# Layer 0 experts of a hybrid diffusion step: 176 tokens dense in float32, 80 tokens by gathered rows, and modulation products in column groups

### Which function is being tuned?

```python
mp = jnp.split(jax.nn.silu(c_ctx) @ w_mod[li] + b_mod[li], 6, axis=-1)   # 1024 -> 6144
...
def blk(xb):                                       # 128 tokens
    ...
    top_s, pos = lax.top_k(cand, PEER_TOPK)
    idx = jnp.take_along_axis(cidx, pos, axis=-1)  # (token, head, 16) of 16384
    g = jax.nn.softmax(top_s, axis=-1).astype(xb.dtype)
    act = jax.nn.gelu(jnp.einsum('thkd,td->thk', u_tab[idx], xb))
    return jnp.einsum('thk,thkd->td', g * act, v_tab[idx])
```

### What does the change do?

Tokens 0 to 175 stay dense, tokens 176 to 255 go by gathered rows. Nothing of the computation is dropped.

**Dense part.** The split parts of `u`, `v`, the tokens and the activations go. A step is 8 float32 products of 176 columns for `u` and 8 for `v`, straight from the ring; for `v` the table is now the weight and the activations move, so the sum comes out transposed (features on partitions). 22 groups instead of 32 make `wd` for 16 steps; `ohA` is computed once and kept.

**Gathered part.** 80 tokens with 128 experts each are 10240 rows of each table, done as 80 items of 128 rows. Two products with a 0/1 table (`spreads`) put the picks of several tokens onto 128 partitions. For each item POOL issues an indirect DMA of 128 rows of 4 KB from `u` and one from `v`, into three buffers each; DVE takes the dot products, ACT the GELU, DVE the weighted sum into two accumulators. About two items go with three steps. Behind the loop the transposed sum is turned, and both parts meet in PSUM.

**Modulation.** `adaln_row` has 32 equal weight columns instead of one, and writes the four partial sums of its 8 products to four groups of 32 PSUM partitions; `adaln_columns` sums the four with a column of ones at 0, 32, 64 and 96. DVE's part in the first four jobs goes to PE. Two of the four `mod0c` jobs now follow `mod0b`; the two others are called `mod0d` and stay. A slot of `ASIDE` is handed back when the whole row is done.

```diff
-NG = T // BUILD
-PER_STEP = NG // SLICE
+DENSE = 176
+PICKS = SIDES // 2 * TOPK
+SETS = [(2, 192), (8, 176)]
+ROWSETS = [PICKS // _e for _e, _t in SETS]
+ITEMS = sum(ROWSETS)
+GBUFS = 3
+NG = DENSE // BUILD
...
+def step_groups(n):
+    if n >= P - SLICE:
+        return []
+    return list(range(NG + NG * n // SLICE, NG + NG * (n + 1) // SLICE))
+def items_until(n):
+    return min(ITEMS, max(0, ITEMS * n // (P - 6)))
```

On SP's queue, when a slot is free, and on POOL:

```diff
-                    sp.wait_ge(s("aside_used"), ASIDE.index(BEFORE[j]) + 1)
+                    stage, n = MOD_AT[BEFORE[j]]
+                    bank_full(sp, stage, row_group(stage, n))
+                elif BEFORE[j] in UV:
...
+                        sp.wait_ge(s("v_done"), 2 * (BEFORE[j] - UV[0]) + 2)
...
+            for n in range(2):
+                bank_full(pool, "mod0d", row_group("mod0d", n))
+            nc.gpsimd.memset(scan_mem[1][0], 0.0).then_inc(s("scan_zeroed1"), 1)
             pool.wait_ge(s("dir_done"), 1)
...
+            for i in range(ITEMS):
+                for name, bufs, rows, used in (("s_u_landed", s_u, "u_rows0", "s_dotted"),
+                                               ("s_v_landed", s_v, "v_rows0", "s_added")):
+                    if i >= GBUFS:
+                        pool.wait_ge(s(used), i - GBUFS + 1)
+                    pool.indirect_dma_start(bufs[i % GBUFS], None, io[rows],
```

On PE, `adaln_row` and the two products of a step:

```diff
-                for k in range(KD):
-                    ins = mm(b[0:1, :], condT[:, k:k + 1], w[:, k, :], start=k == 0, stop=k == KD - 1)
+                for half in range(2):
+                    for j in range(4):
+                        k = 4 * half + j
+                        ins = mm(b[32 * j:32 * j + 32, :], condB[:, k, :], w[:, k, :], start=half == 0, stop=half == 1)
...
+            def u_product(n, groups):
+                u = table(n)[0]
+                for k in range(KD):
+                    ins = mm(psum[:, HBANK[n % 2], 0:DENSE], u[:, k * P:(k + 1) * P], hT[:, k, 0:DENSE],
...
+            def v_product(n, groups):
+                v = table(n)[1]
+                pe.wait_ge(s("g_made"), n + 1)
+                for c in range(KD):
+                    ins = mm(psum[:, c // 2, DENSE * (c % 2):DENSE * (c % 2 + 1)], v[:, c * P:(c + 1) * P], gw[:, n % 2, :],
```

On DVE, in step `n`, around the product with `wd`:

```diff
+            def dot(i):
+                dve.wait_ge(s("s_u_landed%d" % (i % GBUFS)), 16 * (i // GBUFS + 1))
+                V.scalar_tensor_tensor(s_u[i % GBUFS], s_u[i % GBUFS], 1.0, s_x[which(i)], ALU.mult, ALU.mult,
...
+                for i in range(items_until(n - 1), items_until(n)):
+                    weighted_rows(i)
                 dve.wait_ge(s("gelu_done"), n + 1)
...
+                for i in range(items_until(n), items_until(n + 1)):
+                    dot(i)
```

More of the change, by code:

```diff
@@ L83 @@
 MOD_JOB = {_name: _j for (_name, _l), _j in JOB.items() if _name in MODS}
+MOD_AT = {MOD_JOB[_name] + _n: (_name, _n) for _name in MODS for _n in range(MODS[_name][2])}
 SCRATCH = [JOB["scratch", 0] + _n for _n in range(2)]
@@ L89 @@
 SLOT_OF, BEFORE, LANDING, TURN = [], [], [], []
+UV = [JOB["uv", 0] + _n for _n in range(UVJOBS)]
 _turns = 0
 for _j in range(N_JOBS):
[L92 removed]
+    TURN.append(_j - len([_i for _i in ASIDE + UV if _i < _j]))
     if _j in ASIDE:
@@ L933, in _ @@
             key_products(SIDES - 1)
+            pe.wait_ge(s("hrep_ready"), 1)
+            for n in range(2):
+                for h in range(2):
+                    b = bank_free(pe, "xrow", 2 * n + h)
+                    for k in range(4):
+                        ins = nc.tensor.transpose(b[:, k * P:(k + 1) * P], hrep[n][:, 4 * h + k, :], ident[:])
+                    full(ins, 2 * n + h)
             adaln_jobs("mod1b")
@@ L943, in _ @@
                 full(ins, t)
+            pe.wait_ge(s("spreads_in"), 16)
+            for n, g in enumerate(GROUPS["spread0"]):
+                b = bank_free(pe, "spread0", g)
+                full(mm(b[:, 0:3 * PICKS], to_rows[n], picking[0].pick.rearrange("p n c -> p (n c)"),
+                        start=True, stop=True), g)
             for g in range(4, 8):
@@ L1000, in _ @@
             for n in range(P):
-                build = n < P - SLICE
-                g = NG + PER_STEP * n
-                pe.wait_ge(s("u_lo"), n + 1)
+                groups = step_groups(n)
+                if n % 2 == 0:
+                    landed(pe, UV[n // 2])
                 at_least(pe, "gelu_done", n - 1)
-                for k in range(KD):
-                    ins = products(psum[:, HBANK[n % 2], 0:T], [us[:, n % 2, a, k * P:(k + 1) * P] for a in range(2)],
-                                   [xs[:, b, k, :] for b in range(2)], k == 0, k == KD - 1)
-                    if k == KD // 2 - 1 and build:
-                        group(g)
@@ L1011, in _ @@
-                ins.then_inc(s("h_ready"), 1)
-                if n > 0:
-                    v_waits(n - 1)
-                for t in range(TILES):
-                    used = t == 1 and n % 2 == 1 and n < P - 1
-                    if used:
-                        pe.wait_ge(s("v_lo"), n + 1)
-                    if n > 0:
-                        ins = v_tile(n - 1, t, start=n == 1, used=used)
-                        if t == TILES - 1:
-                            ins.then_inc(s("v_done"), 1)
-                    if build and t == 0:
-                        group(g + 1)
@@ L1024, in _ @@
-            v_waits(P - 1)
-            for t in range(TILES):
-                v_tile(P - 1, t, stop=True)
+                u_product(n, groups)
+                if n > 0:
+                    v_product(n - 1, groups)
+                elif len(groups) > 1:
+                    group(groups[1])
+            v_product(P - 1, [])
+            pe.wait_ge(s("yT_ready"), 2)
+            for h in range(2):
+                b = bank_free(pe, "join0", 4 + h)
+                for k in range(4):
+                    ins = nc.tensor.transpose(b[:, k * P:(k + 1) * P], yT[:, 4 * h + k, 0:P], ident[:])
+                full(ins, 4 + h)
@@ new lines, in _ @@
+            pe.wait_ge(s("s_added"), ITEMS)
+            for h in range(2):
+                b = bank_free(pe, "join0", 6 + h)
+                for n in range(2):
+                    mm(b, to_tokens[n], s_out[n][:, 512 * h:512 * h + 512], start=n == 0, stop=False, skip_group_check=True)
+                for k in range(4):
+                    ins = mm(b[0:DENSE - P, k * P:(k + 1) * P], yT[:, 4 * h + k, P:DENSE], ident[:],
+                             start=False, stop=k == 3, skip_group_check=True)
+                full(ins, 6 + h)
@@ L2363, in uv_jobs, with spread_tables @@
     return out.reshape(UVJOBS, P, SLOT)
+def spread_tables():
+    p, out = np.arange(P), []
+    for e, t0 in SETS:
+        out.append(p[:, None] == t0 - P + p[None, :] % (P // e))
+    out += [m.T for m in out]
+    for e, t0 in SETS:
+        out.append(p[:, None] // (P // e) == np.arange(e)[None, :])
+    return np.concatenate(out, 1).astype(np.float32)
 def column(v):
@@ L2492 @@
         "consts": consts, "masks": scan_masks(), "stream": weights(a),
+        "spreads": spread_tables(),
+        "u_rows0": a["peer_u"][0], "v_rows0": a["peer_v"][0],
         "u_rows": a["peer_u"][1], "v_rows": a["peer_v"][1],
```

336 lines of the change are left out of this document (184 added, 152 removed), and 3 rows, old and new, of the table STAGES.

### What did one profiled run look like?

One profiled execution on the slowest core, in us unless ns is written; L12 is line 12 of the kernel. 1 busy time (PEld: TensorE's weight loads), 2 busy tenths in 40 slices (PEclk: granted clock), 3 DMA queues, 4 the chain that ended last, 5 costly groups with the idle time before them and its releaser, 6 DMA issues.

```text
span 2135.4 us, 31126 instructions; the slowest of 8 cores (2119.4 to 2135.4 us)
## 1 busy us (share of the span) xinstructions
PE 1904.1 (89%) x12208; PEld 1417.2 (66%) x12208; DVE 1440.5 (67%) x3211; ACT 670.8 (31%) x1286; POOL 777.2 (36%) x347
## 2 busy tenths in 40 slices
PE   4999889999989899999999999999997987775986
PEld 1824478888674488888888888888895854422332
DVE  3852745554358899999999999999744954164433
ACT  2412522223152144344334444333444411110000
POOL 0500031222061045555555555555443501104552
PEclk8986789999799789999999999999998998786998
DMA  9541200000455424444444444444456330336994
GB/s 297 178 172 52 79 1 1 1 1 11 158 195 200 159 80 158 159 158 158 155 151 151 153 150 153 157 159 158 163 193 200 119 119 0 150 126 212 333 321 161
DMA packets 35795, 304.34 MB, mean 143 GB/s; under 512 B 5869, under 2 KB 6638, under 8 KB 20546
## 3 DMA queue, kind: packets, MB, share of 16 engines
q1 hardware_dynamic: 20018, 244.67, 32.2%
q0 software_dynamic: 15632, 57.66, 8.4%
HBM read 301.75 MB, written 0.57 MB: 142 GB/s over the span
## 4 chain that ended last, share of the span: by engine, by line
PE 51%; DVE 17%; POOL 11%; ACT 9%; DMA 7%; issue 4%; SPq 0%; DVEq 0%; ACTq 0%; POOLq 0%
PE psum L973 16%; POOL vs L519 10%; PE psum L804 7%; PE psum L583 5%; DMA ring<-in_u_rows,shared 5%; DVE shared L1757 5%; PE psum L630 3%; ACT vs L2240 3%; DMA ring<-in_stream 2%; PE psum L638 2%; ACT us L2221 2%; PE psum L1100 2%; PE psum L1171 1%; PE psum L1228 1%; ACT shared L2243 1%
## 5 line engine op out<-in xcount | busy, mean ns | idle before, releaser
L519 POOL TENSOR_TENSOR vs<-ring,vs 128x1024 fp32r<-128x1024 f32 x128 | 476.3, 3721 | 486.2 <-ACT vs L2240 486.2
L973 PE MATMUL psum<-vs,gs 128*128 128x512 f32 x1536 | 403.7, 400 | 19.2 <-POOL vs L519 19.2
L973 PE MATMUL psum<-xs,us 128*128 128x256 f32 x3072 | 415.9, 286 | 0.6 <-ACT wd L2228 0.6
L973 PEld LDWEIGHTS psum<-xs,us 128*128 128x128 f32 x3072 | 394.5, 192 | 11.1 <-issue 0.6
L973 PEld LDWEIGHTS psum<-vs,gs 128*128 128x128 f32 x1536 | 272.9, 189 | 73.7 <-POOL vs L519 27.6
L1757 DVE TENSOR_TENSOR shared<-shared,wd 128x256 f32<-128x256 f32 x128 | 224.7, 1756 | 75.8 <-ACT shared L2243 75.8
L583 PE MATMUL psum<-ring,condT 128*1 128x512 f32 x352 | 170.4, 644 | 21.4 <-DMA ring<-in_stream 21.1
L1717 DVE TENSOR_TENSOR ohA<-rep,shared 128x1024 bf16<-128x1024 bf16 x256 | 174.2, 681 | 0.0
L1735 DVE TENSOR_TENSOR us<-ring,us 128x1024 fp32r<-128x1024 f32 x128 | 155.7, 1216 | 7.5 <-ACT us L2221 7.4
L1926 DVE SCALAR_TENSOR_TENSOR arena<-ring,psum 128x1024 f32<-128x1024 f32 x52 | 63.5, 1221 | 110.5 <-DMA ring<-in_u_rows,shared 96.7
L2240 ACT ACTIVATE vs<-ring 128x1024 fp32r<-128x1024 f32 x128 | 134.3, 1049 | 3.9 <-PE psum L973 3.8
(11 more groups left out here) (453 smaller groups left out, 2753.8 us busy)
## 6 DMA issues: line engine op xcount, KB each, us to landing
ring<-in_stream SPq DMA_DIRECT2D x114, 2048.0 KB, 9.5
ring<-in_dft SPq DMA_DIRECT2D x1, 2048.0 KB, 8.2
arena<-in_filter POOLq DMA_DIRECT2D x1, 1216.0 KB, 15.8
x<-in_x SPq DMA_DIRECT2D x1, 1024.0 KB, 20.3
shared<-in_masks SPq DMA_DIRECT2D x1, 1024.0 KB
arena<-in_window POOLq DMA_DIRECT2D x1, 1024.0 KB, 24.4
ring<-in_u_rows,shared POOLq DMA_INDIRECT x52
ring<-in_v_rows,shared POOLq DMA_INDIRECT x52
```

The lines of the kernel that those rows point to most:

```text
L519: nc.gpsimd.tensor_tensor(vs[:, n % 2, 1, :], table(JOB[("uv", 0)], n)[1], vs[:, n % 2, 0, :].bitcast(F32), ALU.subtract).then_inc(s("v_lo ...
L973: ins = mm(out, a[ka], b[kb], start=start and n == 0, stop=stop and n == 2, skip_group_check=True)
```

### What were the times without the change?

| | us |
|---|---|
| median of 3 runs | 2142.36 (2137.69 to 2143.45) |
| the profiled execution, its own time | 2137.18 |
| its span on core 1, the slowest | 2135.4 |
| spans of the eight cores | 2119.4 to 2135.4, granted clock 0.918 to 0.923 |
| PE busy | 1904.1 (89%) |
| DVE busy | 1440.5 (67%) |
| POOL busy | 777.2 (36%) |
| ACT busy | 670.8 (31%) |
| DMA, mean over the span | 143 GB/s |

### What was expected?

PE's work in the expert loop was taken as the bound. The terms -145 - 11.1 + 8.3 - 2.5 - 0.9 + 5 - 10.6 - 1.2 - 1 + 1 = -158 gave 1984 us on the median, range 1945 to 2030 (62%).

### Did it help?

The kernel now needs 8.0% less time.

| | before | after |
|---|---|---|
| median of the runs | 2142.9 (4 runs) | 1969.3 (4 runs, 1965.7 to 1976.4) |
| ratio, after to before | | 0.920 (95%: 0.916 to 0.924) |
| the profiled execution, its own time | 2137.2 | 1976.4 |
| its span, slowest core (core 1 in both) | 2135.4 | 1974.5 |
| spans of the eight cores | 2119.4 to 2135.4 | 1942.1 to 1974.5 |

Some executions of any version are longer by several per cent, with a lower granted clock on the cores of one die or both (one of the four before, 2277.5 us, and one of the two of a4, 2330.8): the ratios leave them out, the medians count them.

A forecast was written before the change was run, and what follows sets the result against it.

The forecast's parts named there:

- The loop: Expert loop: PE's 32 records of 152 ns plus groups, with 10 us of waits, take 710 us, 145 less.
- rival 1: Expert loop: mixed transfers reach only 262 to 290 GB/s and become the bound, total 1995 to 2072 us; chance 17%.
- Rival 3: Expert loop: a gather's round trip of 36 us sets the pace, 250 us over forecast, total 2234; chance 4%.
- Behind the loop: After the loop: PE's transposes and joining products, after copies, with nothing beside them, add 8.3 us.
- First groups: Ahead of the loop: 22 first groups instead of 32, at 2.23 us for two, give -11.1 us.
- (a): First four modulation jobs: PE's 3.9 us takes the place of DVE's products, -2.5 us.
- (b): Modulation job `mod0a`: a shorter row gives -0.9 us.
- (c): `mod0b` with two `mod0c` jobs: three jobs to load instead of one, +5 us (-1.5 fast rows, +15 slow).
- (e): Modulation job `mod1a`: a shorter row gives -1.2 us.
- (f): `mod1b` and `mod1c`: DVE's choice is ready at 690.4 us, so 20 us saved on PE give 1.
- (d): Ahead of the scans: DVE's chain ends last, first scan product at 270.4 instead of 280.98 us, -10.6 whatever a row takes.
- column groups don't overlap: Rival on modulation rows: the four column groups run one after another, +21 us, total about 2005; chance 15%.

The follow-up runs named there:

- a4: Kernel before, with unsplit float32 products and all 256 tokens dense, the splits still made: 2269.8 us, where the kernel before took 2137.1.
- a1: Changed kernel with only the first three gathers per table issued, DVE and ACT work kept: 1962.9 us, ratio 0.918 to the kernel before.
- a2: Changed kernel with 128 instead of 176 columns in the u and v products, all transfers kept: 1947.2 us, ratio 0.909 to the kernel before.
- c4: Changed kernel with one gather buffer per table instead of three: 2158.9 us, a single execution.
- a3: Changed kernel with two gather buffers per table instead of three: 1969.6 us, ratio 0.921 to the kernel before.
- b1: Changed kernel without column groups, a modulation row's 8 products all writing partitions 0 to 31: 2019 us, ratio 0.944 to the kernel before.
- c3: Changed kernel with 160 tokens dense and 96 gathered: 2019.8 us, ratio 0.945 to the kernel before.
- b2: Changed kernel with the two moved modulation jobs back ahead of the scans: 1976.8 us, ratio 0.925 to the kernel before.
- b3: Changed kernel with every modulation job's slot given back when its own row is done: 1967.8 us, ratio 0.920 to the kernel before.
- c1: Changed kernel with the seven modulation jobs from mod0b to mod0d spread ahead of, within and behind the attention: 1967.2 us, ratio 0.919 to the kernel before.
- c2: Changed kernel with those seven modulation jobs spread around the attention and each slot given back by its own row: 1965.1 us, ratio 0.920 to the kernel before.

### Why was the prediction right, and where its steps were not?

**The loop, -145 forecast, -164.7 measured.** The mechanism held: 32 records a step with the columns as price. The three terms were each a little dear: the record 149.4 ns instead of 152 (4096 of them, 10.6 us), a group 0.45 us instead of 0.5 (154, 7.7 us), and the waits for transfers 2 to 8 us instead of 10. The first two are within the bounds given (148 to 160 ns, 0.4 to 0.54 us); each came true below the value that was taken. (By the prediction's own terms the bounds of the loop are 668 and 739 us, not 671 and 741; the forecast doesn't rest on them.)

**The transfers.** "They fit, with 3 to 8% to spare" held, with a smaller margin: a1 puts PE's work at 682 us and a2 the transfers at 669, 2% apart. The rate was 324 GB/s, at the upper of the two rows that I had (308 and 325), and not between them and the 262 behind the loop: rival 1 read a stretch with a share of 0.82, and the objection to it (queues not full) was the right one. Rival 3 needed a round trip of 32 to 36 us; c4 has 10.9 from item to item with one gather in flight per table, and a3 shows that it is below 17 with two. The steps without groups, which I had at 5.5 us for want of data, took 4.78 at the end (16 records in 2.39 us twice), with late landings ahead of them: PE is busy 43.5 of the 47.2 us from 1400 us on.

**DVE.** The product with `wd` (L1838) takes 337 ns where it took 1756, so "0.4" was right. That the 1.76 came from POOL's split beside it is borne out by a4, which has the same operation on the same 256 numbers:

```profile
L1756 DVE TENSOR_TENSOR shared<-shared,wd 128x256 f32<-128x256 f32 x128 | 78.1, 610 | 237.1 <-ACT shared L2242 237.1
```

There it starts behind POOL's split (1003.73 us; the split ends at 1002.91) and takes 0.6 us; in the kernel before it started within the split (1003.33; the split runs from 1000.99 to 1004.89). POOL's split suffered too, 3.7 us on the mean against 2.4 in a4. DVE is busy 364 of 600 us, 3.3 us a step against the 3.6 forecast.

**Behind the loop**, +7.8 against +8.3: the joins took 5.6 us (5.3 forecast), the transposes 1.1 (1.8) and the copies with their waits 0.9 (1.2). **First groups**: 29.6 us instead of 36.0 on core 1, -6.4 against -11.1. 22 groups at 1.11 us would be 24.5; of the 5.1 beyond, 3.8 are two stretches in which DVE stands still between the tables, 3.4 and 0.5 us long; the first is

```profile
728.45 3.36 another core or an unknown queue
```

The trace doesn't name what it waits for, and no run separates it. It isn't POOL's clearing of the two accumulators (L565), which is over at 724.4 us, before the first group.

**The modulation rows.** Here the prediction missed most. The step "if the next product can start beside the second record only, 8 products take 9 records: 3.9 us. I take that" was wrong at full clock: the four groups run beside each other, 6.96 / 1.85 = 3.8 times. b1, which has no groups, takes 6.98 us for the same 16 records. The Trainium skill, "TensorE: Matmul & The Clock Gate", Part 3, has three column tiles at 2.38 times. A row worked out from it would be 2.9 us, an estimate; the trace has 1.85. But a row half as long as forecast gave nothing more, for what ends last is then something else. By the places on core 1:

- (a) and (b): the product behind `mod0a` came 3.5 us earlier (118.7 instead of 122.2), as the two terms said together (-3.4).
- Between it and `mod0b` 2.5 of this were lost again: the 16 records of that product (L760) took 8.4 us instead of 5.6, at a granted clock of 0.63 instead of 0.95. The prediction has no such term. It is told below.
- (c): from the first row of `mod0b` to the attention it took 33.7 us instead of 28.0, +5.6 against +5, with two waits for transfers of 10.4 and 10.8 us in it. So the attention began at 167.1 us instead of 162.5.
- (e): `mod1a` lost 0.5 against the -1.2.
- (f): ACT's step to the choice's exponential came at 691.0 instead of 690.0. The prediction had named what hides the rows (DVE's choice at 690) and not what takes their place: 15.8 us of transfer, at 311 GB/s and a DMA share of 0.98.

**(d), ahead of the scans**, -10.6 forecast. The first scan product came at 280.01 against 280.98. Step by step it held: from `lora` on, nothing but DVE's chain and POOL's memset lies there, and the memset comes 5 us ahead of the product, as worked out. But all of it hangs on the end of the attention, and that was 8.9 us later (231.1 instead of 222.2). The forecast had carried +5 for this in its sum; so of the -10.6, 9.9 were there, and were used up. "Whatever a row takes" is true of the short rows only: in b1 the two rows of `mod0d`, 16.9 us on core 5, end last and pass through ACT's exponentials into DVE's chain.

**The rival "column groups don't overlap"** was priced at +21 with 15%. It did not come, but b1 shows its price, 50 us. Against the changed kernel, in the median core, b1 is 9.9 us behind at the product after `mod0a`, 24.7 at the attention, 32.3 at the memset ahead of the scans and 43.1 at the first group. Priced were 6 for (a) and `mod1d` together, 10 for (c), nothing for the scans and 5 for the choices: it took more of each row as hidden behind transfers and choices than was.

**What made core 1 the slowest** is a thing that the prediction did not have: how long the attention takes at the clock that is granted, 67.3 us on core 1 and 56.2 on the fastest. It is told below. In the sum, -21.3 was forecast for all ahead of the loop; the median core got -10.9, core 1 -4.4. That this and the loop's 20 us cancel is luck.

### What carries over to other kernels?

Where two resources are brought near their limits at once, leave out each alone before moving more work: a kernel without its gathers and one with fewer columns showed in two runs that PE and the transfers are within 2% of each other at 176 and 80 tokens, and 160 and 96 tokens were slower, as the transfers' rate said. When rows that wait for loads are made shorter, work out when the next load lands before counting the time saved; the gain ends at the transfer, and spreading the rows over later stages only helps where the engine is free there. A term that rests on an untried overlap should be costed at both ends for every place where it stands, not only where it seemed to be on the path. And what stands behind shortened work may run at a lower clock: here that took back 2.5 of the 3.5 us gained in front.

### What was not expected of the hardware?

**Stream and gathers together move as much as either alone.** 2 MB jobs and gathers of 4 KB rows held 323 to 326 GB/s for 600 us on each core, all eight at work, against 308 for jobs and 325 for gathers alone; a2 and c3, in which PE waits for them, have 326 to 329 and 323 to 330.

**Four groups of columns cost one.** 16 float32 records of 512 columns to four groups of partitions took 1.85 us, those to one group 6.98 (b1).

**A shorter row costs clock behind it.** The mean granted clock of a core fell from 0.92 to 0.89. One place shows how. Behind the row of `mod0a` PE waits for DVE and ACT, then takes a product of 16 records (L713 before, L760 after). Core 1 from the row to that product and in it, before and after (columns as in the earlier trace rows):

```profile
113.40:122.20 8.80, 8.29 (x28) 2.34 (x28) 2.88 (x10) 4.31 (x17) 1.31 (x2) 1.00 0.03 11
122.20:127.80 5.60, 5.58 (x17) 3.36 (x18) 0.00 (x0) 1.82 (x6) 0.00 (x0) 0.95 0.91 275
```

```profile
109.60:118.70 9.10, 5.02 (x32) 3.52 (x32) 2.88 (x10) 4.32 (x14) 1.29 (x2) 0.77 0.06 16
118.70:127.00 8.30, 8.30 (x18) 4.64 (x19) 0.00 (x0) 2.19 (x7) 0.00 (x0) 0.63 0.99 302
```

PE was busy 8.3 of 8.8 us ahead of the product and is busy 5.0 of 9.1 now. The product takes 5.4 to 5.6 us on all eight cores before, 6.8 to 8.4 on all eight after. b1 is the control: the same program with rows of 7.0 us, and the product takes 5.4 to 5.7 on all eight.

**The attention takes 56 to 67 us in one and the same kernel, and the granted clock goes with it.** Stretches of the changed kernel, two of core 1 and then one of core 2:

```profile
180.00:200.00 20.00, 17.98 (x29) 6.65 (x28) 3.70 (x10) 4.31 (x14) 0.00 (x0) 0.50 0.00 0
200.00:220.00 20.00, 19.27 (x56) 10.50 (x54) 5.97 (x16) 4.58 (x16) 0.00 (x0) 0.61 0.00 0
200.00:220.00 20.00, 13.34 (x65) 9.52 (x65) 7.67 (x18) 8.68 (x19) 0.00 (x0) 0.90 0.00 1
```

0.50 is 1.2 GHz. Core 2, which is granted 0.90 from 200 us on, needs 56.3 us from the first transposes of the attention to the first `lora` product; core 1 needs 67.3. In the kernel before the eight cores needed 62.0 to 64.7 us, so the change spread them (56.2 to 67.3) rather than slowed them all. Nor is it a matter of the core or the program: a1 and a2 are the same up to the loop, and in a1 all eight cores took 65.3 to 67.1 us there, in a2 56.0 to 61.7. Differences of a few microseconds between single executions at a point behind the attention therefore mean little, the ones above of core 1 too; the ratios, over several executions, are what b2, b3, c1 and c2 are judged by. Ahead of it PE had been busy 8.0 of 13 us on core 1 (150 to 163 us, clock 0.55) and 9.5 on core 2 (0.63). In c1, where no transfer is waited for, the cores take 67.9 to 71.7 us, some 10 of which are the rows put into it; what is left, 58 to 62, lies within the spread of the changed kernel. So no run here shows what sets the clock within the attention, and it stays open.
